# One decoder layer on one core: the order of the vector and scalar engines' work within a head pair is changed

## The chip, the cores and the metric

The kernel runs on one core of a Trainium2 chip. The metric is the device time of one execution in microseconds (us). The median of three runs of the kernel before is 933.32 us (932.67 to 934.85). Engine names are those of the profile: PE is the matrix engine, DVE the vector engine, ACT the scalar engine, POOL the gpsimd engine, SP the engine that issues most DMAs.

## The reference, cut to what matters

One decoder layer in float32 for 512 tokens and 1024 channels: an adaLN modulation computed from the condition `c`, a dilated-window attention over three head groups, mixed by their softmax denominators, an output projection, and a gated FFN with a causal convolution of width 3, then a final norm.

```python
cond = jax.nn.silu(c)
mod = cond @ w_ada[i] + b_ada[i]
sh1, sc1, g1, sh2, sc2, g2 = jnp.split(mod, 6, axis=-1)
h = modulate(x, norm_mix[i], sh1, sc1)
qkv = (h @ w_in).reshape(B, S, 3, DSW_GROUPS, DSW_HEADS, DSW_HEAD_DIM)   # 3 groups, 16 heads of 64
...                                       # per group: banded softmax(q k) v, and its log denominator
weights = jax.nn.softmax(jnp.stack(lses, axis=0), axis=0)
o = jnp.sum(weights[..., None] * jnp.stack(outs, axis=0), axis=0)
x = x + g1[:, None, :] * (o.reshape(B, S, D_MODEL) @ w_out)
h = modulate(x, norm_ffn[i], sh2, sc2)
x = x + g2[:, None, :] * conv_ffn(h, ...)
return rms_norm(x, norm_final)
```

The modulation of the later sub-layers (`cond @ w_ada`) is computed a piece at a time beside the attention.

## The kernel before, in words

Every float32 matmul is done in a split form. A weight tile `raw` is turned into a high part `wh` (ACT, `split_h`, L1398) and a low part `wl = raw - wh` (DVE, `split_l`, L1811), and PE sums three products: low times high, high times high, high times low. So every weight block goes through DMA, then ACT, then DVE, then PE, in that order.

The attention works through the 16 heads in 8 pairs. `first_pair` projects the first one; then `pair(n)` runs for n = 1 to 7. In this text "pair n" is one pass of `pair(n)`: it projects the values of pair n on PE (`half_strip`, L982 to L984, three strips), then the q and k columns of three groups g = 0, 1, 2 as `block(n, g)` (L1122), and between these the scores (L1005, L1012), the turning of probabilities (L1045) and the weighing of values (L1069) of the pair of heads that was projected before. `last_pair` follows, then the output projection and the FFN.

A `block(n, g)` is a 2x2 product in seven half-size products (a Strassen-Winograd scheme), each of 12 matmuls at L1116 to L1118, which run one after another. Its weight operands are four splits, called SUM0, DIRECT, SUM1 and LAST. SUM0 and SUM1 are sums of weight halves: POOL issues an accumulating DMA (L840, L843) and DVE adds two more tiles in `sum_pair` (L1971, L1973); only then can ACT split SUM0. The results of the products are taken out of PSUM by ACT (`copy_block`, `take_block`) and corrected by three additions on DVE (`add_block(n, g, k)`, k = 1, 2, 3, at L1984 and L1986). PE waits for these: the sixth product for addition 1, the seventh for addition 2, and the first product of the next block for addition 3, as in

```python
pe.wait_ge(block_added, 3 * i)           # block(n, g), g > 0: ahead of its first product
pe.wait_ge(block_l[SUM0], i + 1)         # ahead of the second
pe.wait_ge(block_added, 3 * i + 1)       # ahead of the sixth
pe.wait_ge(block_added, 3 * i + 2)       # ahead of the seventh
```

Other work in `pair(n)`:

- `mask_scores(n, d)` on DVE masks the scores and finds their maximum, `exponentials(n, d)` on ACT follows it.
- `mix_first` (DVE, 16 small copies and three small operations, L1927 to L1936) needs all four exponentials, `exponent_of_mix` (ACT, L1480) needs `mix_first`, `mix_second` (DVE, five small operations, L1941 to L1948) needs that, and `weigh` (L1896) needs `mix_second`.
- `read_ada(n, tiles)` on DVE accumulates one 128x512 tile of `w_ada` each (L1909). Tiles 4 to 7 need a DMA of 1 MB (`load_ada(n, 1)`, L633); the DMA after it reuses the buffer and waits for tile 7.
- `low_output(n - 1)` (DVE, L1962) forms the low part of the attention output, read only by the output projection.
- `take_group(n, 0)` (DVE, L1866) copies turned values out of PSUM.

Each engine runs its instructions strictly in the order in which the program lists them; the lists are written out by hand, one for each engine, and semaphores join them. There is no planner. SP issues the weight loads in its own fixed order. `load_block(n, 2, 1)` waits in that order until the low part of LAST of block (n, 0) is done, then come `load_ada(n + 1, 0)` and the first half of the sums of block (n, 2).

Of the kernel before, what the change touches and what calls it, by code (L numbers as in the profile page):

```python
# [81 lines left out]
def decoder_layer(nc, x, c, w_ada, b_ada, norm_mix, norm_ffn, attn_w_in, attn_w_out,  # L82
# [13 lines left out]
    with ctx:  # L96
# [15 lines left out]
        wl = tensor(ctx, "wl", [P, FRING, KT, P], F32R)  # L112
# [436 lines left out]
        def split_block(split, n, g, kind, ready, dst):  # L549

            i = block_of(n, g)
            if kind in (SUM0, SUM1):
                slot, tiles = (1, slice(0, KT)) if kind == SUM0 else (2, slice(0, KT))
                r = pair_sum[:, (0 if kind == SUM0 else 2):(2 if kind == SUM0 else 4)].rearrange("p a t n -> p (a t) n")
                came = pair_sums, 2 * i + (1 if kind == SUM0 else 2)
            else:
                at, count = block_raw(n, g, 0 if kind == DIRECT else 1)
                slot, tiles = (0, slice(0, KT)) if kind == DIRECT else (3, slice(0, HK))
                r = raw_of(at) if kind == DIRECT else raw_of(at)[:, HK:KT]
                came = raw_in[at], 16 * count  # L560
            if dst is wh:
                split(*came, r, wh[:, slot, tiles], block_slot_free(n, g, kind), ready[kind])
            else:
                split(block_h[kind], i + 1, r, wh[:, slot, tiles], wl[:, slot, tiles], ready[kind])
# [801 lines left out]
        def _(act):  # L1366
# [111 lines left out]
            def exponent_of_mix(n):  # L1478
                act.wait_ge(mix_dve, MIX_STEPS * (n - 1) + 3)
                nc.scalar.activation(mix[:, 3:5], mix[:, 1:3], ACT.Exp, scale=SCORE_SCALE).then_inc(mix_act, 1)  # L1480

            def copy_block(n, g, k):

                i = block_of(n, g)
                r, q, z = block_banks(g)
                kind, hf, bank = (("q", 0, r), ("k", 1, q), ("q", 1, r))[k - 1]
                act.wait_ge(block_prod, PRODUCTS * i + k)
                if k == 1:
                    act.wait_ge(scored, 4 * (n - 1) + (2 if g == 0 else 4))
                src, dst = half_in_order(g, kind, bank, (q_t if kind == "q" else k_t)[:, g], hf)  # L1490
                nc.scalar.activation(dst, src, ACT.Copy).then_inc(block_copied, 1)
# [30 lines left out]
            def pair(n):  # L1522

                before = strips_before(n)
                if n > 1:
                    split_v(split_h, n, 2, h_ready, wh)
                take_strip(before, "v", 0, unit_bank(0), v_t[:, n % 2])
                split_block(split_h, n, 0, SUM0, block_h, wh)
                if n == 1:
                    split_v(split_h, n, 2, h_ready, wh)  # L1530
                if n > 1:
                    high_output(n - 1)
                exponentials(n, 2)
                take_strip(before + 1, "v", 1, unit_bank(1), v_t[:, (n + 1) % 2])
                split_block(split_h, n, 0, DIRECT, block_h, wh)
                exponentials(n, 3)
                pair_low_ready(n, 0)
                split_block(split_h, n, 0, SUM1, block_h, wh)
                take_values(n)
                take_strip(before + 2, "v", 2, unit_bank(2), v_t[:, n % 2])  # L1540
                split_block(split_h, n, 0, LAST, block_h, wh)

                for k in (1, 2, 3):
                    copy_block(n, 0, k)
                split_block(split_h, n, 1, SUM0, block_h, wh)
                split_block(split_h, n, 1, DIRECT, block_h, wh)
                exponent_of_mix(n)
                pair_low_ready(n, 1)
                split_block(split_h, n, 1, SUM1, block_h, wh)
                take_block(n, 0)  # L1550
                split_block(split_h, n, 1, LAST, block_h, wh)

                for k in (1, 2, 3):
                    copy_block(n, 1, k)
                take_probs(n, 0, True)
                take_probs(n, 1, True)
                split_block(split_h, n, 2, DIRECT, block_h, wh)
                split_block(split_h, n, 2, SUM0, block_h, wh)
                pair_low_ready(n, 2)
                split_block(split_h, n, 2, SUM1, block_h, wh)  # L1560
                take_block(n, 1)
                split_block(split_h, n, 2, LAST, block_h, wh)

                copy_block(n, 2, 1)
                take_probs(n, 2, True)
                take_probs(n, 3, True)
                copy_block(n, 2, 2)
                copy_block(n, 2, 3)
                if n < PAIRS - 1:
                    split_v(split_h, n + 1, 0, h_ready, wh)  # L1570
                    split_v(split_h, n + 1, 1, h_ready, wh)
                else:
                    split_out(split_h, 0, h_ready, wh)
                    split_out(split_h, 1, h_ready, wh)
                copy_output(n)
                exponentials(n + 1, 0)
                if n == PAIRS - 1:
                    split_out(split_h, 2, h_ready, wh)
                take_block(n, 2)
                exponentials(n + 1, 1)  # L1580
                if n == PAIRS - 1:
                    high_output(n)
# [174 lines left out]
        def _(dve):  # L1757
# [279 lines left out]
            def pair(n):  # L2037

                if n > 1:
                    split_v(split_l, n, 2, l_ready, wl)  # L2040
                    read_ada(n, (3,))
                else:
                    read_ada(n, range(4))
                sum_pair(n, 0)
                split_block(split_l, n, 0, SUM0, block_l, wl)
                if n == 1:
                    split_v(split_l, n, 2, l_ready, wl)
                mask_scores(n, 2)
                mask_scores(n, 3)
                if n > 1:  # L2050
                    low_output(n - 1)
                read_ada(n, (4, 5))
                split_block(split_l, n, 0, DIRECT, block_l, wl)
                read_ada(n, (6, 7))
                split_block(split_l, n, 0, SUM1, block_l, wl)
                take_group(n, 0)
                mix_first(n, 4)
                split_block(split_l, n, 0, LAST, block_l, wl)
                sum_pair(n, 1)

                add_block(n, 0, 1)
                split_block(split_l, n, 1, SUM0, block_l, wl)
                add_block(n, 0, 2)
                split_block(split_l, n, 1, DIRECT, block_l, wl)
                add_block(n, 0, 3)
                mix_second(n)
                split_block(split_l, n, 1, SUM1, block_l, wl)
                weigh(range(4))

                split_block(split_l, n, 1, LAST, block_l, wl)  # L2070
                add_block(n, 1, 1)
                take_group(n, 2)
                take_ada(n)
                take_probs(n, 0, True)
                take_probs(n, 1, True)
                sum_pair(n, 2)
                add_block(n, 1, 2)
                split_block(split_l, n, 2, DIRECT, block_l, wl)
                add_block(n, 1, 3)
                split_block(split_l, n, 2, SUM0, block_l, wl)  # L2080
                weigh(range(4, 8))
                split_block(split_l, n, 2, SUM1, block_l, wl)

                split_block(split_l, n, 2, LAST, block_l, wl)
                take_probs(n, 2, True)
                take_probs(n, 3, True)
                add_block(n, 2, 1)
                if n < PAIRS - 1:
                    split_v(split_l, n + 1, 0, l_ready, wl)
                    split_v(split_l, n + 1, 1, l_ready, wl)  # L2090
                else:
                    split_out(split_l, 0, l_ready, wl)
                    split_out(split_l, 1, l_ready, wl)
                add_block(n, 2, 2)
                mask_scores(n + 1, 0)
                add_block(n, 2, 3)
                mask_scores(n + 1, 1)
                if n == PAIRS - 1:
                    split_out(split_l, 2, l_ready, wl)
                else:  # L2100
                    read_ada(n + 1, range(3))
                add_output(n)
                if n == PAIRS - 1:
                    low_output(n)
# [316 lines left out]
```

## Time and profile before

| | |
|---|---|
| median of three runs | 933.32 us |
| the profiled execution itself | 934.85 us |
| its span in the profile | 933.0 us |
| PE busy | 907.6 us (97%) |
| DVE busy | 684.9 us (73%) |
| ACT busy | 493.5 us (53%) |
| the chain that ended last | PE 82%, DVE 8%, DMA 4%, issue 2%, ACT 2% |

The busy times are means over stages of different kinds. The first step is to cut the span into the passes of `pair(n)`. The scores of each pair at L1012 make a good mark, as they come once per pass; they start at 165.1, 224.6 and 285.2 us for pairs 2, 3 and 4.

### The profile page before, as it was taken

The numbers are of one execution on the slowest core, as the hardware profiler recorded it, in microseconds if no ns is written. First come the engines' busy times: TensorE is split into PE (matmuls) and PEld (weight loads), VectorE is DVE, ScalarE is ACT, GpSimd is POOL, SyncE is SP. The second block draws the span as 40 slices with busy tenths as digits, with TensorE's granted clock in tenths as the row PEclk, the third lists the DMA queues.
The fourth block names the chain that finished last, engine by engine and source line by source line (L and its number), as shares of the span: only waits on it lengthen the run. The fifth ranks groups of instructions, "written<-read, shape, count | busy, mean of one in ns | idle before, by whom it ended". The sixth has DMA issues, their size and how long they took to land.

```text
span 933.0 us, 17668 instructions
## 1 busy us (share of the span) xinstructions
PE 907.6 (97%) x6569; PEld 818.6 (88%) x6569; DVE 684.9 (73%) x1420; ACT 493.5 (53%) x898; POOL 87.4 (9%) x117
## 2 busy tenths in 40 slices
PE   8999989999999999999999999999999999999995
PEld 6588789998988989989899888899999999888884
DVE  2658886878878878789697767888888888633325
ACT  6336645656556555565564555656656656432222
POOL 2000010010100001000010002402111111000000
PEclk9999999999999999999999999999999999999999
DMA  9869476666855767647664322478878875522302
GB/s 302 265 167 317 137 170 137 195 168 156 205 137 148 206 155 199 147 134 201 170 142 122 122 68 68 125 161 187 189 181 178 196 179 136 181 91 90 112 0 91
DMA packets 195487, 147.77 MB, mean 158 GB/s; under 512 B 6086, under 2 KB 172126, under 8 KB 195294
## 3 DMA queue, kind: packets, MB, share of 16 engines
q1 hardware_dynamic: 183984, 126.38, 45.4%
q0 software_dynamic: 11232, 20.45, 14.7%
q8 instruction: 41, 0.67, 0.3%
q14 instruction: 24, 0.20, 0.1%
q10 hardware_dynamic: 206, 0.08, 0.0%
HBM read 122.24 MB, written 4.19 MB: 136 GB/s over the span
## 4 chain that ended last, share of the span: by engine, by line
PE 82%; DVE 8%; DMA 4%; issue 2%; ACT 2%; POOL 1%; DVEq 0%; SPq 0%; POOLq 0%; ACTq 0%
PE bank L1291 7%; PE bank L1293 7%; PE bank L1294 7%; PE bank L1116 7%; PE bank L1117 6%; PE bank L1118 6%; PE bank L1340 4%; PE bank L1341 4%; PE bank L1342 4%; PE bank L982 4%; PE bank L984 4%; PE bank L983 4%; PE bank L1069 3%; PE bank L1045 3%; DMA raw<-in_attn_w_in 2%
## 5 line engine op out<-in xcount | busy, mean ns | idle before, releaser
L1811 DVE TENSOR_TENSOR wl<-raw,wh 128x1024 fp32r<-128x1024 f32 (+1 forms) x127 | 138.1, 1093 | 63.6 <-ACT wh L1398 62.5
L1398 ACT ACTIVATE wh<-raw 128x1024 fp32r<-128x1024 f32 (+1 forms) x127 | 121.0, 954 | 61.8 <-PE bank L1342 50.2
L1116 PE MATMUL bank<-mh,wl 128*128 128x256 f32 x336 | 96.1, 286 | 2.9 <-DVE k_t L1984 2.9
L1117 PE MATMUL bank<-mh,wh 128*128 128x256 f32 x336 | 95.1, 283 | 0.0
L1118 PE MATMUL bank<-ml,wh 128*128 128x256 f32 x336 | 94.5, 281 | 0.0
L1291 PE MATMUL bank<-th,wl 128*128 128x256 f32 x304 | 85.5, 281 | 0.9 <-ACT p_copy L1679 0.9
L1293 PE MATMUL bank<-th,wh 128*128 128x256 f32 x304 | 85.4, 281 | 0.0
L1294 PE MATMUL bank<-tl,wh 128*128 128x256 f32 x304 | 85.4, 281 | 0.0
L982 PE MATMUL bank<-hh,wl 128*128 128x512 f32 x208 | 83.1, 399 | 0.0
L1444 ACT ACTIVATE probs<-probs,nmax 128x256 f32<-128x256 f32 (+1 forms) x128 | 61.8, 485 | 39.8 <-DVE nmax L1886 39.8
L984 PE MATMUL bank<-hl,wh 128*128 128x512 f32 x208 | 81.3, 391 | 0.0
L983 PE MATMUL bank<-hh,wh 128*128 128x512 f32 x208 | 81.1, 390 | 0.0
L1116 PE MATMUL bank<-hh,wl 128*128 128x256 f32 x252 | 72.8, 289 | 3.4 <-DVE wl L1811 1.8
L1117 PE MATMUL bank<-hh,wh 128*128 128x256 f32 x252 | 71.4, 283 | 0.0
L1118 PE MATMUL bank<-hl,wh 128*128 128x256 f32 x252 | 71.3, 283 | 0.0
L1116 PEld LDWEIGHTS bank<-mh,wl 128*128 128x128 f32 x336 | 63.8, 190 | 3.3 <-issue 3.3
L1291 PE MATMUL bank<-fh,wl 128*128 128x256 f32 x228 | 64.2, 281 | 0.0
L1118 PEld LDWEIGHTS bank<-ml,wh 128*128 128x128 f32 x336 | 64.1, 191 | 0.0
L1294 PE MATMUL bank<-fl,wh 128*128 128x256 f32 x228 | 64.1, 281 | 0.0
L1293 PE MATMUL bank<-fh,wh 128*128 128x256 f32 x228 | 64.0, 281 | 0.0
L1117 PEld LDWEIGHTS bank<-mh,wh 128*128 128x128 f32 x336 | 63.8, 190 | 0.0
L1340 PE MATMUL bank<-act_h,wl 128*128 128x512 f32 x160 | 62.4, 390 | 0.0
(251 smaller groups left out, 2424.4 us busy)
## 6 DMA issues: line engine op xcount, KB each, us to landing
raw<-in_attn_w_in SPq DMA_DIRECT2D x72, 512.0 KB, 5.2
ada_raw<-in_w_ada SPq DMA_DIRECT2D x16, 1024.0 KB, 6.9
raw<-in_ffn_w_up SPq DMA_DIRECT2D x25, 512.0 KB, 4.2
pair_sum<-in_attn_w_in SPq DMA_DIRECT2D x42, 256.0 KB, 3.9
pair_sum<-raw POOLq DMA_DIRECT2D x42, 256.0 KB, 4.2
sums<-in_ffn_w_up SPq DMA_DIRECT2D x36, 256.0 KB, 3.3
raw<-in_ffn_w_down SPq DMA_DIRECT2D x17, 512.0 KB, 3.5
sums<-raw POOLq DMA_DIRECT2D x27, 256.0 KB, 4.9
```

Of the source, the lines that this page charges most:

```text
L982: nc.tensor.matmul(bank[:], wl[:, slot, t], xh[:, t], start=(t == 0), stop=False)
L983: nc.tensor.matmul(bank[:], wh[:, slot, t], xh[:, t], start=False, stop=False)
L984: last = nc.tensor.matmul(bank[:], wh[:, slot, t], xl[:, t], start=False, stop=(t == KT - 1))
L1116: nc.tensor.matmul(out, low, xh[:, t], start=(start and t == 0), stop=False, skip_group_check=True)
L1117: nc.tensor.matmul(out, high, xh[:, t], start=False, stop=False, skip_group_check=True)
L1118: last = nc.tensor.matmul(out, high, xl[:, t], start=False, stop=(stop and t == HK - 1), skip_group_check=True)
L1291: nc.tensor.matmul(bank[:, 0:HALF], low, xh[:, t], start=(fresh and t == 0), stop=False, skip_group_check=True)
L1293: nc.tensor.matmul(bank[:, 0:HALF], high, xh[:, t], start=False, stop=False, skip_group_check=True)
L1294: last = nc.tensor.matmul(bank[:, 0:HALF], high, xl[:, t], start=False, stop=(final and t == HK - 1), skip_group_check=True)
L1340: nc.tensor.matmul(y[:], wl[:, u, o], act_h[:, u], start=start, stop=False)
L1398: nc.scalar.activation(dst, src, ACT.Copy).then_inc(done, 1)
L1811: nc.vector.tensor_tensor(dst, src, high.bitcast(F32), ALU.subtract).then_inc(done, 1)
```

## The change

On ACT, `exponent_of_mix(n)` moves ahead of the SUM0 and DIRECT high splits of block (n, 1). On DVE, within the same pass, `low_output(n - 1)` and both `read_ada` calls move behind splits that they preceded, `mix_first(n, 4)` moves behind the LAST split, `sum_pair(n, 1)` moves from ahead of `add_block(n, 0, 1)` to behind it, and `mix_second(n)` moves from behind `add_block(n, 0, 3)` to ahead of it. No instruction is added or removed, and no wait is changed.

```diff
@@ ACT, pair(n)
                 for k in (1, 2, 3):
                     copy_block(n, 0, k)
+                exponent_of_mix(n)
                 split_block(split_h, n, 1, SUM0, block_h, wh)
                 split_block(split_h, n, 1, DIRECT, block_h, wh)
-                exponent_of_mix(n)
                 pair_low_ready(n, 1)
@@ DVE, pair(n)
                 mask_scores(n, 2)
                 mask_scores(n, 3)
+                split_block(split_l, n, 0, DIRECT, block_l, wl)
+                read_ada(n, (4, 5))
+                split_block(split_l, n, 0, SUM1, block_l, wl)
+                take_group(n, 0)
                 if n > 1:
                     low_output(n - 1)
-                read_ada(n, (4, 5))
-                split_block(split_l, n, 0, DIRECT, block_l, wl)
                 read_ada(n, (6, 7))
-                split_block(split_l, n, 0, SUM1, block_l, wl)
-                take_group(n, 0)
+                split_block(split_l, n, 0, LAST, block_l, wl)
+
                 mix_first(n, 4)
-                split_block(split_l, n, 0, LAST, block_l, wl)
+                add_block(n, 0, 1)
                 sum_pair(n, 1)
-
-                add_block(n, 0, 1)
                 split_block(split_l, n, 1, SUM0, block_l, wl)
                 add_block(n, 0, 2)
                 split_block(split_l, n, 1, DIRECT, block_l, wl)
+                mix_second(n)
                 add_block(n, 0, 3)
-                mix_second(n)
                 split_block(split_l, n, 1, SUM1, block_l, wl)
                 weigh(range(4))
```

## Rows read from the trace of the kernel before

**Rows 1.** The page: busy us of each engine (share of the span), instructions.
```profile
PE 907.6 (97%) x6569; PEld 818.6 (88%) x6569; DVE 684.9 (73%) x1420; ACT 493.5 (53%) x898; POOL 87.4 (9%) x117
```
**Rows 2.** Stretches: length, busy us (instructions) of each engine, clock, DMA; pairs 1 to 3.
```profile
98.00:165.10 67.10, 61.43 (x472) 55.89 (x468) 51.11 (x125) 36.19 (x72) 5.11 (x6) 0.97 0.63 157
165.10:224.60 59.50, 59.50 (x481) 54.96 (x480) 49.33 (x124) 34.33 (x70) 5.12 (x6) 1.00 0.66 168
224.60:285.20 60.60, 59.75 (x481) 55.02 (x480) 49.40 (x124) 34.35 (x70) 5.12 (x6) 1.00 0.63 166
```
**Rows 3.** Timeline of PE, pair 2: start us, us; seventh product, next block's first.
```profile
184.86 0.28 PE L1116 MATMUL bank<-mh,wl 128*128 128x256 f32 x1
...
186.28 0.28 PE L1116 MATMUL bank<-hh,wl 128*128 128x256 f32 x1
```
**Rows 4.** Timeline of DVE, pair 2, in brackets the idle time before.
```profile
169.41 0.68 DVE L1962 TENSOR_TENSOR ol<-o_sum,oh 128x512 fp32r<-128x512 f32 x1
170.02 1.53 DVE L1909 SCALAR_TENSOR_TENSOR acc<-ada_raw,cond,acc 128x512 f32<-128x512 f32 x2
...
174.59 1.22 DVE L1811 TENSOR_TENSOR wl<-pair_sum,wh 128x1024 fp32r<-128x1024 f32 x1 [0.24 <-ACT wh L1398]
...
176.33 2.79 DVE L1927 COPY swap<-stat 32x8 f32<-32x8 f32 x16
...
179.55 0.69 DVE L1811 TENSOR_TENSOR wl<-raw,wh 128x512 fp32r<-128x512 f32 x1
180.15 0.68 DVE L1971 TENSOR_TENSOR pair_sum<-pair_sum,raw 128x512 f32<-128x512 f32 x1
...
182.21 0.64 DVE L1986 TENSOR_TENSOR q_t<-bank,q_t 128x256 f32<-128x256 f32 x1 [0.65 <-PE bank L1118]
182.76 1.22 DVE L1811 TENSOR_TENSOR wl<-pair_sum,wh 128x1024 fp32r<-128x1024 f32 x1
183.89 0.42 DVE L1984 SCALAR_TENSOR_TENSOR k_t<-bank,k_t 128x256 f32<-128x256 f32 x1
...
185.36 0.65 DVE L1986 TENSOR_TENSOR q_t<-bank,q_t 128x256 f32<-128x256 f32 x1
185.91 0.17 DVE L1941 TENSOR_TENSOR mix<-stat,mix 128x16 f32<-128x16 f32 x1
...
186.91 1.22 DVE L1811 TENSOR_TENSOR wl<-pair_sum,wh 128x1024 fp32r<-128x1024 f32 x1
...
192.18 0.62 DVE L1986 TENSOR_TENSOR q_t<-bank,q_t 128x256 f32<-128x256 f32 x1 [1.48 <-PE bank L1118]
```
**Rows 5.** Timeline of ACT, pair 2: high parts of DIRECT (block 0) and SUM0 (block 1).
```profile
170.59 1.05 ACT L1398 ACTIVATE wh<-raw 128x1024 fp32r<-128x1024 f32 x1
...
181.22 1.09 ACT L1398 ACTIVATE wh<-pair_sum 128x1024 fp32r<-128x1024 f32 x1
```
**Rows 6.** Timeline of PE, pair 1: the products that start late.
```profile
111.04 0.39 PE L1116 MATMUL bank<-hh,wl 128*128 128x256 f32 x1 [1.85 <-DVE wl L1811]
...
119.89 0.39 PE L1116 MATMUL bank<-hh,wl 128*128 128x256 f32 x1 [1.48 <-DVE q_t L1986]
...
123.13 0.36 PE L1116 MATMUL bank<-hh,wl 128*128 128x256 f32 x1
...
136.43 0.36 PE L1116 MATMUL bank<-mh,wl 128*128 128x256 f32 x1 [2.05 <-DVE k_t L1984]
```
**Rows 7.** Timeline of DVE, pair 1.
```profile
108.32 1.54 DVE L1909 SCALAR_TENSOR_TENSOR acc<-ada_raw,cond,acc 128x512 f32<-128x512 f32 x2 [3.70 <-DMA ada_raw<-in_w_ada]
...
122.35 0.64 DVE L1986 TENSOR_TENSOR q_t<-bank,q_t 128x256 f32<-128x256 f32 x1
...
134.35 0.69 DVE L1971 TENSOR_TENSOR pair_sum<-pair_sum,raw 128x512 f32<-128x512 f32 x1 [2.25 <-DMA pair_sum<-raw]
```
**Rows 8.** Timeline of SP's DMA issues, pair 1: the k weights of block (1, 2).
```profile
118.02 0.37 SPq L630 DMA_DIRECT2D raw<-in_attn_w_in  x1
```
**Rows 9.** Stretch in pair 1, behind PE's third idle time: columns as in rows 2.
```profile
136.70:140.10 3.40, 3.40 (x18) 3.40 (x17) 3.40 (x8) 1.39 (x3) 0.00 (x0) 0.51 0.00 0
```

## The prediction

> **What bounds the kernel now.** I read the page first: PE is busy for 97% of the span [rows 1]. That mean hides where PE waits, so next I cut the span at the scores of each pair. Pair 2 takes 59.50 us and PE is busy for all of it; pairs 4 to 7 show the same. Pair 3 takes 60.60 and pair 1 takes 67.10, with PE at a granted clock of 0.97 there [rows 2]. So in six of the seven passes PE sets the time and DVE (49.3 of 59.5 us busy) is covered, but not by much. What matters is how close DVE comes to PE at each point where PE waits for it. The timelines of PE and DVE show that. In pair 2, addition 2 of block (2, 0) starts at 183.89 and ends 0.42 later, at 184.31, and PE needs it at 184.86. Addition 3 runs 185.36 to 186.01 and PE needs it at 186.28 [rows 3, 4]. The margins are 0.55 and 0.27 us. All the moved code lies on DVE's way to these two additions.
>
> **The steady pair, on pair 2's times.** DVE starts an operation a little before the one ahead has ended, so I price each by the distance to the next start. From rows 4: low_output 0.61, one pair of ada tiles about 1.45, mix_first 3.22 (176.33 to 179.55), LAST split 0.60, addition 1 0.55, a 1024-wide split 1.13 (182.76 to 183.89), addition 2 0.34 (its 0.42 less an overlap of 0.08 as between SUM0's split and it), mix_second 1.00 (185.91 to 186.91), SUM1 split with take_group 1.74.
>
> First, the new head. The masks end at 169.41. DIRECT's low split now comes first, but its high part is made on ACT from 170.59 to 171.64 [rows 5], behind exponentials that do not move. DVE stands idle for 2.26 us that low_output and the first two ada tiles filled before. DIRECT runs 171.67 to 172.81, two ada tiles to 174.3, and SUM1 starts at 174.59 as before, held by ACT again [rows 4]. SUM1 and take_group end at 176.33. Now low_output (to 176.94) and ada tiles 6 and 7 (to 178.39) still have to be done, then LAST (to 178.99) and mix_first (to 182.21). Addition 1 starts at 182.21: the same time as before, since PE's product held it before [rows 4]. But sum_pair, which was finished by then (it began at 180.15), is not even started.
>
> Second, SUM0. sum_pair's first addition runs from 182.76 to 183.45. Only then can ACT make the high part of SUM0, which it began at 181.22 before [rows 5]: 183.48 to 184.54. The low part follows on DVE at 184.58 and blocks its queue until 185.71. Addition 2 is queued behind it and runs 185.71 to 186.13. PE wanted it at 184.86, so its seventh product starts some 1.3 us late.
>
> Third, addition 3. Behind addition 2 stand DIRECT (186.05 to 187.18) and, new, mix_second (to 188.18). DIRECT's high part follows SUM0's on ACT and is done by 185.5. Addition 3 runs 188.18 to 188.83. From the end of an addition to PE's start it took 0.14 us in pair 1 (122.35 + 0.64 = 122.99, then 123.13) [rows 6, 7]. PE starts the next block at 188.97 instead of 186.28: 2.69 late. The first matmuls after a wait are longer, 0.36 against 0.28 [rows 3, 6], which makes 2.75 us. The first delay lies inside this one (186.2 plus a product of 1.42, the step between rows 3, is 187.6), so they are not added. The lag lies between nothing and 0.15, which makes 2.55 to 2.8.
>
> Does it come back later in the pass? No: behind this point DVE has idle time (1.48 us ahead of the next addition 1 [rows 4]) and PE has none, so PE runs from there as before, 2.75 us later. weigh, the next consumer, shifts by less than PE does. In the next pass everything starts from PE's scores again, so each of pairs 2 to 7 pays: 6 x 2.75 = 16.5 us.
>
> ACT's edit: exponent_of_mix needs mix_first's end, 182.3, and takes 0.2; ACT would wait until 183.48 for sum_pair anyway. It costs nothing. Without that cover (if sum_pair had stayed ahead) it would hold SUM0's split for up to 1.1 us. DMAs: SP's load_block(n, 2, 1) waits for LAST's low part, which starts 1.16 us earlier than before (178.39 instead of 179.55). The next ada load waits for tile 7, done 4.1 us later than before but still ahead of LAST, so it is not held up. POOL's queue only follows these. Pair 3's extra 1.10 us [rows 2] hangs on such a transfer, as in pair 1 below; it gets 1.1 us earlier while PE gets 2.75 later, so that loss goes: -1.1.
>
> **Pair 1.** It has three holes: 1.85, 1.48 and 2.05 us [rows 6]. The first is DIRECT's low part, queued behind ada tiles whose DMA held DVE for 3.70 us until 108.32 [rows 7]. With DIRECT first it is done by 107.8, and PE starts the block at 109.1. DVE goes on from 108.32: two ada tiles to 109.77, SUM1 and take_group to 111.50, two ada tiles to 112.95, LAST to 113.55, mix_first to 116.77, addition 1 to 117.4. PE wants this at 109.1 + 5 x 1.42 = 116.2 and starts at 117.4 (before, 119.89). From there the steady chain repeats: sum_pair at 117.3, SUM0 on ACT 118.0 to 119.1, low part to 120.2, addition 2 to 120.65, DIRECT to 121.7, mix_second to 122.7, addition 3 to 123.35, PE at 123.5. Before it was 123.13 [rows 6], so 0.35 of loss and all gain is given back. What remains is the third hole, where a transfer was 2.25 us late [rows 7]. The load behind it was issued at 118.02 [rows 8], when LAST was done; now that is at 113.6. So the wait should go, and with it the lower clock behind it. From the first product of block 1 to the next scores pair 2 takes 224.6 - 186.3 = 38.3 and pair 1 took 165.1 - 123.1 = 42.0. Pair 1: +0.35 - 3.65 = -3.3 us (bounds: +0.4 if the third hole stays, -3.6).
>
> **Sum.** 16.5 - 1.1 - 3.3 = +12.1 us on the profiled execution's 934.85 (span 933.0 and 1.85 around it): 947.0. The median of the runs is 1.5 lower, and I cannot see whether pair 3's late transfer was in those too. Median plus 12.1 is 945.4; plus 13.2, if it was not, 946.5. I take 946.2.
>
> **The clock.** After the 2.05 us hole PE's granted clock was 0.51 for the next 3.4 us [rows 9], its 1.2 GHz level. Pair 1 lost 3.65 us against 2.05 of hole, so the low clock cost about 1.6. After the holes of 1.85 and 1.48 us PE went on at its full rate. The new holes are 1.3 and 1.3 us with one product between them, 2.6 in sum within about 4 us. Each is shorter than any that was followed by a fall, the sum is longer. The bounds are nothing and 1.6 per pair, 11.2 over seven; I take nothing, as each hole is nearest to the 1.48 row, and leave room for a few falls. The Trainium skill, "TensorE: Matmul & The Clock Gate", section "HAM oscillation — how this bites in real kernels", describes a loop that loses its clock anew in every iteration at a recurring wait. By that rule the time is rival one's. The fall in pair 1 agrees with it, its first two holes do not.
>
> **Rivals.**
> 1. PE's clock falls in most pairs. For: rows 9, and two holes close together. Against: two holes of 1.85 and 1.48 without a fall. Time: 946.2 + 7 x 1.6 = 957. Chance 0.12.
> 2. The delay is halved, because only addition 2's lateness of 1.3 us counts, for example if mix_second overlaps PE better than I count. For: DVE's starts overlap by about 0.1. Against: PE's wait for addition 3 stands in the code. Time: 933.3 + 6 x 1.33 - 4.4 = 937. Chance 0.05.
> 3. It comes out faster: DVE's idle time (10 us of each 59.5) covers the moved sum_pair, and only the late transfers go. Place: addition 2 of block (n, 0); it decides where that addition ends before 184.86, on pair 2's times, for which SUM0's split would have to start 1.3 us sooner. Price: -3.3 - 1.1 = -4.4, so 928.9. Against it is the count above, row by row. Chance 0.03.
>
> **Numbers.** The forecast has 0.80. Its own range is 943 to 949: the lag bounds are worth -1.2 and +0.3, pair 1's bounds -0.3 and +3.7. For clock falls in up to three or four pairs I reach up to 952. The rest is left out above and below. A change of 0.2% is about what a measurement of this kernel can tell. Slower by more than that: 0.80 + 0.12 + 0.05 less a little for surprises, 0.95; faster 0.03, same 0.02.
>
> **What would show it.** In the profile of the changed kernel, pairs 2 to 7 take about 62.2 us each instead of 59.5. DVE idles 2.3 us for ACT ahead of DIRECT's low part of block 0. PE shows two new waits per pair: at the seventh product of block 0 on addition 2 (L1984) and at the first product of block 1 on addition 3 (L1986). ACT's SUM0 split waits for L1971. In pair 1 the holes of 1.85 and 2.05 are gone. A period near 59.5 in pairs 4 to 7 would prove me wrong, as would one near 64, which means the clock.

## The result

The changed kernel takes 947.46 us (median; 946.78 to 948.07 in four timed runs) against 933.0 us (931.78 to 934.85) for the kernel before. It is slower by 14.5 us: ratio 1.0153, 95% interval 1.0134 to 1.0173. The forecast was 946.2 in a range of 943 to 952, with slower at 0.95.

The profiled execution took 945.77 us, with a span of 944.0. The page hardly shows where the time went. Its first lines:

```profile
span 944.0 us, 17661 instructions
## 1 busy us (share of the span) xinstructions
PE 907.9 (96%) x6569; PEld 817.3 (87%) x6569; DVE 685.7 (73%) x1420; ACT 493.6 (52%) x898; POOL 87.4 (9%) x117
```

The busy times of [rows 1] are the same within 1 us. So no work got slower, and all of it is waiting. Cut at the scores (L1012) the profile does show it. These are the stretches for pairs 1 to 4 of the changed kernel, with the columns of [rows 2]:

```profile
96.70:160.50 63.80, 60.46 (x481) 55.27 (x480) 51.34 (x126) 36.06 (x72) 5.11 (x6) 1.00 0.63 165
160.50:222.80 62.30, 59.96 (x480) 55.08 (x480) 49.39 (x124) 34.42 (x70) 5.13 (x6) 1.00 0.62 161
222.80:285.10 62.30, 59.94 (x480) 55.05 (x480) 49.40 (x124) 34.42 (x70) 5.28 (x6) 1.00 0.60 161
285.10:347.50 62.40, 59.99 (x480) 55.10 (x481) 49.50 (x124) 34.42 (x70) 5.15 (x6) 1.00 0.61 160
```

Pairs that took 59.50 now take 62.3 to 62.4. Pair 3 has lost the extra 1.10 us it had in [rows 2]. PE's waits over the whole span name the place (us in total, times, longest):

```profile
PE bank L1116 <- DVE k_t L1984: 9.9, 7, 1.7
PE bank L1116 <- DVE q_t L1986: 7.6, 8, 1.0
```

There is one wait for addition 2 (L1984) and one for addition 3 (L1986) in each of the seven passes, and one wait for addition 1 in pair 1. Pair 2 in detail is the answer to [rows 3]. PE's timeline of the changed kernel, the seventh product of block (2, 0) and the first of block (2, 1):

```profile
181.71 0.36 PE L1116 MATMUL bank<-mh,wl 128*128 128x256 f32 x1 [1.34 <-DVE k_t L1984]
...
184.36 0.36 PE L1116 MATMUL bank<-hh,wl 128*128 128x256 f32 x1 [0.99 <-DVE q_t L1986]
```

And DVE's timeline of the same stretch, to be read against [rows 4]:

```profile
167.02 1.23 DVE L1811 TENSOR_TENSOR wl<-raw,wh 128x1024 fp32r<-128x1024 f32 x1 [2.17 <-ACT wh L1398]
...
174.33 2.90 DVE L1927 COPY swap<-stat 32x8 f32<-32x8 f32 x16
...
177.65 0.63 DVE L1986 TENSOR_TENSOR q_t<-bank,q_t 128x256 f32<-128x256 f32 x1
178.19 0.68 DVE L1971 TENSOR_TENSOR pair_sum<-pair_sum,raw 128x512 f32<-128x512 f32 x1
178.91 0.69 DVE L1973 TENSOR_TENSOR pair_sum<-raw,pair_sum 128x512 f32<-128x512 f32 x1
180.00 1.23 DVE L1811 TENSOR_TENSOR wl<-pair_sum,wh 128x1024 fp32r<-128x1024 f32 x1 [0.41 <-ACT wh L1398]
181.15 0.42 DVE L1984 SCALAR_TENSOR_TENSOR k_t<-bank,k_t 128x256 f32<-128x256 f32 x1
181.48 1.21 DVE L1811 TENSOR_TENSOR wl<-raw,wh 128x1024 fp32r<-128x1024 f32 x1
182.61 0.17 DVE L1941 TENSOR_TENSOR mix<-stat,mix 128x16 f32<-128x16 f32 x1
...
183.60 0.61 DVE L1986 TENSOR_TENSOR q_t<-bank,q_t 128x256 f32<-128x256 f32 x1
```

ACT's high part of SUM0 between the two, held by the first addition of sum_pair:

```profile
178.90 1.06 ACT L1398 ACTIVATE wh<-pair_sum 128x1024 fp32r<-128x1024 f32 x1 [0.91 <-DVE pair_sum L1971]
```

All of the forecast's chain is there. DVE idles 2.17 us for ACT where other work stood before. mix_first ends at addition 1's start. sum_pair comes behind that, ACT needs its result, and DVE idles another 0.41 us for ACT's high part. Addition 2 ends at 181.57 and PE goes on at 181.71; addition 3 ends at 184.21 and PE goes on at 184.36. Pair 2's scores start 4.65 us earlier than in the kernel before. With that added, PE starts the seventh product 1.50 us later than in [rows 3] and the next block 2.73 us later.

### The profile page after: what moved, and what is told of

Read it like the earlier page. It is cut to its first block, busy times and chain, and to the rows that moved or that the text cites. A ratio compares the mean times of both kernels' runs of the same rounds, so it can differ in the third digit from the quotient of the medians.

```text
span 944.0 us, 17661 instructions
## 1 busy us (share of the span) xinstructions
PE 907.9 (96%) x6569; PEld 817.3 (87%) x6569; DVE 685.7 (73%) x1420; ACT 493.6 (52%) x898; POOL 87.4 (9%) x117
## 4 chain that ended last, share of the span: by engine, by line
PE 83%; DVE 9%; ACT 4%; issue 2%; POOL 1%; DVEq 0%; ACTq 0%; POOLq 0%
PE bank L1291 7%; PE bank L1293 7%; PE bank L1294 7%; PE bank L1116 6%; PE bank L1117 6%; PE bank L1118 6%; PE bank L982 4%; PE bank L984 4%; PE bank L983 4%; PE bank L1340 4%; PE bank L1342 4%; PE bank L1341 4%; PE bank L1069 3%; PE bank L1045 3%; DVE wl L1811 2%
## 5 line engine op out<-in xcount | busy, mean ns | idle before, releaser
L1398 ACT ACTIVATE wh<-raw 128x1024 fp32r<-128x1024 f32 (+1 forms) x127 | 120.9, 953 | 61.3 <-PE bank L1342 50.2
L1444 ACT ACTIVATE probs<-probs,nmax 128x256 f32<-128x256 f32 (+1 forms) x128 | 61.8, 485 | 39.8 <-DVE nmax L1886 39.8
L1116 PEld LDWEIGHTS bank<-mh,wl 128*128 128x128 f32 x336 | 63.4, 189 | 11.3 <-issue 11.1
L1117 PEld LDWEIGHTS bank<-mh,wh 128*128 128x128 f32 x336 | 63.4, 189 | 0.0
L1340 PE MATMUL bank<-act_h,wl 128*128 128x512 f32 x160 | 62.4, 390 | 0.0
```

The costliest lines, as they stand in the source:

```text
L1116: nc.tensor.matmul(out, low, xh[:, t], start=(start and t == 0), stop=False, skip_group_check=True)
L1117: nc.tensor.matmul(out, high, xh[:, t], start=False, stop=False, skip_group_check=True)
L1340: nc.tensor.matmul(y[:], wl[:, u, o], act_h[:, u], start=start, stop=False)
L1398: nc.scalar.activation(dst, src, ACT.Copy).then_inc(done, 1)
```

## The experiments

Pair times below are from scores to scores in each run's profile. The kernel before was timed beside each group; its medians there were 931.8, 932.9, 932.8 and 933.1 us.

| run | pair 2 | pair 3 | pair 4 | median us | ratio to before (95%) |
|---|---|---|---|---|---|
| before | 59.5 | 60.6 | 59.5 | 933.0 | |
| changed | 62.3 | 62.3 | 62.4 | 947.5 | 1.0153 (1.0134 to 1.0173) |
| changed, again | 62.4 | 62.3 | 62.3 | 947.2 | 1.0149 (1.0131 to 1.0167) |
| e1: sum_pair alone | 61.2 | 61.2 | 61.2 | 942.5 | 1.0102 (1.0085 to 1.0119) |
| e2: mix_second alone | 60.9 | 60.4 | 60.4 | 937.0 | 1.0042 (1.0026 to 1.0059) |
| e3: head alone | 60.7 | 60.8 | 60.9 | 937.7 | 1.0057 (1.0038 to 1.0076) |
| e4: ACT's move alone | 59.5 | 60.6 | 59.5 | 931.9 | 1.0001 (0.9986 to 1.0017) |
| e5: changed, mix_second back | 61.3 | 61.4 | 61.4 | 941.0 | 1.0083 (1.0064 to 1.0102) |
| e6: changed, sum_pair back | 61.7 | 61.7 | 61.8 | 943.2 | 1.0110 (1.0094 to 1.0126) |
| e7: changed, ACT's move back | 62.3 | 62.3 | 62.3 | 947.0 | 1.0148 (1.0131 to 1.0165) |

My theory A was that the cost is a chain through DVE's queue: sum_pair, SUM0's high part on ACT, its low part, additions 2 and 3. Rival B put all of it on DVE's idle time for ACT at DIRECT, as that is what the eye falls on first. Rival C blamed ACT's edit.

**One part at a time.** Run e1:

```diff
-                sum_pair(n, 1)
-
                 add_block(n, 0, 1)
+                sum_pair(n, 1)
```

> The kernel before with one move alone: sum_pair(n, 1) behind add_block(n, 0, 1). Theory A (the cost is the chain sum_pair, SUM0 high on ACT, SUM0 low, additions 2 and 3): SUM0's high part starts at 183.5 instead of 181.2 on pair 2's times, addition 3 ends at 187.8 instead of 186.0, and each of pairs 2 to 7 takes 61.3 us instead of 59.5 (+1.8). Pair 3's late transfer goes (-1.1), pair 1 gains or loses under 2. Time about +8 to +10 us, 941 to 943. Rival B (the cost is DVE's idle time for ACT, as DIRECT comes first): this run has no such idle time, pairs stay at 59.5 and the time at 933.

The pairs take 61.2 us, +1.7. Rival B falls with it: this kernel has no idle time at DIRECT and loses 1.7 us per pair all the same. The median is 10.7 us above that of the kernel before beside it, a little over the 8 to 10 expected. (The profiled execution, 946.9 us, was the slowest of the five; some 3 us of that lie behind the attention.) PE's timeline of this run, pair 2, where addition 2 is late as in the changed kernel (1.34):

```profile
186.16 0.36 PE L1116 MATMUL bank<-mh,wl 128*128 128x256 f32 x1 [1.24 <-DVE k_t L1984]
```

Run e2:

```diff
-                add_block(n, 0, 3)
                 mix_second(n)
+                add_block(n, 0, 3)
```

> The kernel before with one move alone: mix_second(n) ahead of add_block(n, 0, 3). Theory A: addition 3 starts 1.0 us later, its margin to PE is 0.27 us or less, and each of pairs 2 to 7 takes 60.4 us (+0.9); addition 2 is in time and PE has one new wait per pair, on L1986. Total about +3.5 to +5 us, 937 to 938. Rival B (DVE idle for ACT): 59.5 per pair and 933.

It is +0.9 per pair, with PE's wait on addition 3 alone (0.66 us at 185.26). Pair 2 took 60.9, as a late transfer (0.5 us) came in pair 2 instead of pair 3. The median is 5.2 us above that of the kernel before beside it. mix_second is 1.0 us of work, and 0.9 of it reaches the end, so the margin ahead of addition 3 was worth about 0.1 and not the 0.27 us that the two rows seemed to show (below).

Run e3, the head alone (`sum_pair` still ahead of addition 1):

```diff
-                if n > 1:
-                    low_output(n - 1)
-                read_ada(n, (4, 5))
                 split_block(split_l, n, 0, DIRECT, block_l, wl)
-                read_ada(n, (6, 7))
+                read_ada(n, (4, 5))
                 split_block(split_l, n, 0, SUM1, block_l, wl)
                 take_group(n, 0)
-                mix_first(n, 4)
+                if n > 1:
+                    low_output(n - 1)
+                read_ada(n, (6, 7))
                 split_block(split_l, n, 0, LAST, block_l, wl)
+                mix_first(n, 4)
                 sum_pair(n, 1)
```

> The kernel before with the head alone reordered: DIRECT first, LAST ahead of mix_first, and so on; sum_pair stays ahead of addition 1, mix_second and ACT's order as before. Theory A: sum_pair runs 182.2 to 183.5 on pair 2's times and now holds up addition 1 itself; PE waits 0.8 us at its sixth product, a little at the seventh, and for addition 3, 1.3 us in all: 60.8 us per pair in pairs 2 to 7. Pair 1 gains about 4.7 us and pair 3's late transfer goes, so the total is +1 to +3 us, 934 to 936. Rival B (DVE's idle time for ACT carries the whole cost): 62.3 per pair and 943 or more.

The pairs are as expected, 60.7 to 60.9, so DVE's 2.17 us of idle time costs 1.3 us at most; the rest was slack. The total came out higher than expected, 937.7 against 934 to 936, and 5.9 us above the kernel before beside it. The profiled executions differ by only 2.7 us (937.54 against 934.85), inside the expected 1 to 3. The miss is in pair 1. The 4.7 us of gain were counted from the one profile of the kernel before, whose pair 1 was long (see e4), and this run's pair 1 gained 3.2 us even on that one (64.6 against 67.8 from scores to scores). In it addition 1 was late by 2.52 us, and PE then ran at half its clock:

```profile
118.53 0.49 PE L1116 MATMUL bank<-hh,wl 128*128 128x256 f32 x1 [2.52 <-DVE q_t L1986]
```

The stretch behind it in the same run, in the columns of [rows 9], with a granted clock of 0.57 on average:

```profile
118.50:122.50 4.00, 3.97 (x20) 3.97 (x21) 3.60 (x8) 0.90 (x2) 0.00 (x0) 0.57 0.92 241
```

Run e4, ACT's exponent ahead of the two splits and nothing else:

> The kernel before with ACT's move alone: exponent_of_mix(n) ahead of the SUM0 and DIRECT high splits of block (n, 1). Theory A: mix_first is done at 179.6, before ACT gets there, so SUM0's high part starts 0.1 us later and nothing waits: 59.5 us per pair, 933. Rival B says the same; rival C (ACT's new wait holds the SUM0 split): over 60 us per pair.

No difference, and rival C falls. As this run's DVE order is that of before, it is also a second look at the old order, which turned out useful. Its pairs 2 and 3:

```profile
162.70:222.20 59.50, 59.50 (x481) 54.97 (x480) 49.38 (x124) 34.22 (x70) 5.14 (x6) 1.00 0.66 169
222.20:282.80 60.60, 59.76 (x481) 55.03 (x480) 49.48 (x124) 34.22 (x70) 5.14 (x6) 1.00 0.65 166
```

Pair 3's 1.1 us came back in a second execution, so it is no accident of one run. It does not come in every execution of that order, though: e8 to e11 below keep it in pairs 2 to 7, and their late transfer comes in pair 2 (e8, e11) or in no pair at all (e9, e10). Pair 1 was 2.1 us shorter here than in the profile of before, 65.7 against 67.8 us.

**One part taken back.** The changed kernel again, beside the next three:

> The changed kernel once more, on the chip of the next three. Theory A: pairs 2 to 6 at 62.3 to 62.4 us as before (scores to scores), pair 7's at +2.8. Two profiled executions of the old DVE order had pair 1 ending at 165.1 and 162.7 us, so pair 1 is what varies; of the changed kernel I expect its end between 160 and 162.5, and no late transfer in any pair. Time 945 to 948.

Measured as expected: 62.2 to 62.4 per pair, and pair 1 ended at 160.75.

Run e5:

```diff
-                mix_second(n)
                 add_block(n, 0, 3)
+                mix_second(n)
```

> The changed kernel with mix_second(n) back behind add_block(n, 0, 3). Theory A (additions 2 and 3 are one chain with five small operations in it): each of pairs 2 to 7 is 1.0 us shorter than in the changed kernel, 61.3 us; PE's wait for addition 2 stays at 1.3 to 1.4 us, its wait for addition 3 falls from 1.0 to nearly nothing. Total 6 to 7 us less than the changed kernel, 939 to 941. Rival B (DVE's idle time for ACT): no difference to the changed kernel.

The pairs are 61.3 to 61.4, 1.0 us shorter, and the time is 6.2 us below that of the changed kernel. In pair 2 PE waits 1.33 us for addition 2 and has no listed wait for addition 3. There is a short one all the same. Addition 3 ends at 183.58 and the next block starts 0.14 later, just behind the end of the last matmul of the seventh product. DVE's row, then PE's:

```profile
182.95 0.63 DVE L1986 TENSOR_TENSOR q_t<-bank,q_t 128x256 f32<-128x256 f32 x1
```
```profile
183.42 0.28 PE L1118 MATMUL bank<-ml,wh 128*128 128x256 f32 x1
183.72 0.36 PE L1116 MATMUL bank<-hh,wl 128*128 128x256 f32 x1
```

Matmuls without a break start 0.12 us apart and take 0.28, so a delay of up to 0.16 us leaves no idle time in the profile. The listed waits therefore add up to less than a pass grows.

Run e6:

```diff
-                add_block(n, 0, 1)
                 sum_pair(n, 1)
+                add_block(n, 0, 1)
```

> The changed kernel with sum_pair(n, 1) back ahead of add_block(n, 0, 1). Theory A: mix_first now ends at 182.2 on pair 2's times, sum_pair holds addition 1 until 183.5, PE waits for additions 1, 2 and 3, and the last is the old margin plus mix_second: 61.7 to 61.8 us for each of pairs 2 to 6 against 62.3 to 62.4 in the changed kernel. Total 3 to 4 us less than the changed kernel, 943 to 944. If the three DVE edits were additive by their runs alone (+1.3 for the head, +0.9 for mix_second) it would be 61.7 as well; if the slack of 0.27 us was counted twice, 61.9.

Measured 61.7 to 61.8 and 943.2; PE's listed waits per pair are 0.6 to 0.7 us for addition 1 and 1.0 for addition 3, none for addition 2. sum_pair's move is worth 1.7 us per pair on the old order (e1) and only 0.6 on the new one (62.35 less 61.75), because the new head has already eaten the slack that sum_pair stood in.

Run e7, ACT's move undone:

> The changed kernel with ACT's move undone: exponent_of_mix(n) behind SUM0 and DIRECT again. Theory A: ACT's wait for mix_first lay inside its wait for sum_pair, but the exponent now comes only after two splits of 1 us each, at about 185.5 on pair 2's times, and mix_second stands ahead of addition 3 and starts at 187.2: still in time. So 62.3 to 62.4 us per pair, no difference. Rival C (ACT's edit carries part of the cost): below 62 us. Rival D (the ACT edit is what the DVE edit needs): above 62.5.

No difference in the pairs or the time.

No run takes the head back and keeps the two other moves. By the runs alone it adds 2.8 - 1.7 - 0.9 = 0.2 us to them. By the rows it is 0.1: with the 4.65 us added, addition 1 starts at 182.30 in the changed kernel, against 182.21 in [rows 4].

**Pair 1 by itself, and a version that beats both.** In pair 1 the new order does help: it takes 63.7 and 63.9 us from scores to scores in the two profiles of the changed kernel, against 67.8 (before) and 65.7 (e4). Run e8 has the changed DVE order for n == 1 only:

```diff
+                if n == 1:
+                    ...        # the changed order, DIRECT to add_block(n, 0, 3)
+                else:
+                    ...        # the order of before
```

> The changed DVE order in pair 1 alone, the order of before in pairs 2 to 7 and on ACT. Theory A: pair 1 takes 63.5 to 65 us from scores to scores, as in the changed kernel's two profiles (63.7 and about 64), against 65.8 to 67.1 in the order of before; pairs 2 to 7 take 59.5, with or without one late transfer of 1 us. Time 1.5 to 3 us less than before, 930 to 931.5. Rival: pair 1's gain is given back by a late transfer in pair 2 or 3, and the time is that of before.

930.0 us, ratio 0.9973 (0.9961 to 0.9985). Pair 1 took 63.8 us. One late transfer of 0.9 us came in pair 2, so the rival saw something real, but it took only part of the gain.

Run e9 gives pair 1 an order of its own, with mix_first and mix_second out of the way of the additions:

```diff
+                if n == 1:
+                    split_block(split_l, n, 0, DIRECT, block_l, wl)
+                    read_ada(n, (4, 5))
+                    split_block(split_l, n, 0, SUM1, block_l, wl)
+                    take_group(n, 0)
+                    read_ada(n, (6, 7))
+                    split_block(split_l, n, 0, LAST, block_l, wl)
+                    sum_pair(n, 1)
+                    add_block(n, 0, 1)
+                    split_block(split_l, n, 1, SUM0, block_l, wl)
+                    add_block(n, 0, 2)
+                    split_block(split_l, n, 1, DIRECT, block_l, wl)
+                    add_block(n, 0, 3)
+                    mix_first(n, 4)
+                    split_block(split_l, n, 1, SUM1, block_l, wl)
+                    mix_second(n)
+                else:
+                    ...        # the order of before
```

On ACT, `exponent_of_mix(1)` goes behind `copy_block(1, 1, 2)`.

> The kernel before, with another order in pair 1 alone: DIRECT first as in the changed kernel, LAST early, sum_pair ahead of addition 1, and mix_first, its exponent and mix_second behind addition 3. Pairs 2 to 7 keep the order of before. Theory A: PE's waits at the sixth and seventh product and at block 1 go in pair 1, at most 1 us is left where weigh comes late; pair 1's scores-to-scores time is 60 to 61.5 us against 65.8 and more in the old order. Pairs 2 to 7 at 59.5 with one late transfer of 1 us in pair 2 or 3. Time 4 to 6 us less than before, 926 to 928. Rival E (pair 1 is bound by its transfers): PE waits for the transfer of block (1, 2) all the longer, and the gain is under 2 us.

My expectation fell: 933.0 us, ratio 1.0003 (0.9986 to 1.0020). Pair 1 took 66.6 us. All listed waits for additions had gone, and one new hole took their place. PE's timeline, then ACT's:

```profile
124.25 0.55 PE L1116 MATMUL bank<-mh,wl 128*128 128x256 f32 x1 [3.75 <-ACT k_t L1497]
```
```profile
122.77 1.06 ACT L1398 ACTIVATE wh<-pair_sum 128x1024 fp32r<-128x1024 f32 x1 [6.82 <-DMA pair_sum<-raw]
123.73 0.37 ACT L1497 ACTIVATE k_t<-bank 128x256 f32<-128x256 f32 x1
```

ACT waited 6.82 us for the transfer behind SUM1, and `take_block(1, 0)`, which PE needs first and which needs no transfer, stood behind it in the queue. The clock fell too, to 0.51 over the next 6.1 us. Rival E had the right size of gain, under 2 us, though the late transfer was one of block (1, 1) and not of block (1, 2). The old order had hidden it: there the same high part started at 121.70 and PE came to block (1, 1) at 123.13. So in run e10 ACT's order in pair 1 is changed, and weigh goes ahead of SUM1's low part on DVE:

```diff
+                if n == 1:
+                    take_block(n, 0)
+                    split_block(split_h, n, 1, LAST, block_h, wh)
+                    copy_block(n, 1, 1)
+                    copy_block(n, 1, 2)
+                    exponent_of_mix(n)
+                    pair_low_ready(n, 1)
+                    split_block(split_h, n, 1, SUM1, block_h, wh)
+                    copy_block(n, 1, 3)
+                else:
+                    ...        # the order of before
```

> As e9_first_pair_new, with ACT's order in pair 1 changed too: take_block(1, 0), LAST's split and the first two copies of block (1, 1) stand ahead of the SUM1 split, which waits for the late transfer (122.7 us in e9), and weigh stands ahead of SUM1's low part on DVE. Theory A: the 3.75 us hole and the low clock behind it (some 3 us more) go; PE may wait up to 1 us at the probabilities or for SUM1. Pair 1 takes 60 to 61.5 us from scores to scores. Time 926 to 928, which beats the kernel before by 0.5 to 0.7%. Rival: the next transfer (block (1, 2)) binds instead and half of it is lost, 930.

929.0 us, ratio 0.9965 (0.9951 to 0.9978). The hole of 3.75 us is gone, but pair 1 took 63.4 us, not 60 to 61.5, and the median is above the 926 to 928 expected. sum_pair(1, 2) did not wait for its transfer in this run, so the rival's mechanism is not what was left. A wait of 2.28 us is left, for addition 2 of block (1, 1), with sum_pair(1, 2) ahead of it on DVE. It is the same kind of queue again:

```profile
132.70 0.36 PE L1116 MATMUL bank<-mh,wl 128*128 128x256 f32 x1 [2.28 <-DVE k_t L1995]
```

Run e11 moves that too, in pair 1:

```diff
+                if n == 1:
+                    add_block(n, 1, 2)
+                    split_block(split_l, n, 2, DIRECT, block_l, wl)
+                    add_block(n, 1, 3)
+                    sum_pair(n, 2)
+                    weigh(range(4, 8))
+                    split_block(split_l, n, 2, SUM0, block_l, wl)
+                else:
+                    ...        # the order of before
```

> As e10_first_pair_act, with one more exchange in pair 1 alone: sum_pair(1, 2) and SUM0's low part of block (1, 2) go behind additions 2 and 3 of block (1, 1), and weigh(4..7) ahead of that low part. Theory A: the 2.28 us PE still waited at 132.7 us in e10 (addition 2 of block (1, 1), queued behind sum_pair(1, 2)) shrinks to under 1 us, and SUM0, needed only behind 3.6 us of other PE work, is in time. Pair 1 takes 61.5 to 62.5 us instead of 63.4, the time is 927 to 928.5. Rival: the transfer of the second sum of block (1, 2), which landed at 134.4 us in e10, binds next, and pair 1 stays at 63 or more, 929.

927.2 us, ratio 0.9935 (0.9917 to 0.9953), with PE's wait down to 0.94. Its stretches for pairs 1 to 3 (the first is cut half a us ahead of the scores, which start at 97.15; pair 1 took 61.7):

```profile
96.60:158.90 62.30, 60.86 (x483) 55.39 (x481) 52.55 (x128) 36.10 (x75) 5.12 (x6) 1.00 0.64 169
158.90:219.30 60.40, 59.72 (x480) 54.99 (x480) 49.37 (x124) 34.43 (x70) 5.12 (x6) 1.00 0.65 166
219.30:278.80 59.50, 59.50 (x481) 54.97 (x480) 49.43 (x124) 34.36 (x70) 5.13 (x6) 1.00 0.67 168
```

This beats both kernels, by 0.65% and 2.1%. Nearly all of it is in pair 1, where there was something to gain.

## Why the prediction was right or wrong

**The steady pair.** The steps came out one by one. Addition 1 was not late (by 0.1 us at most) and additions 2 and 3 were. PE started the seventh product 1.50 us late and the next block 2.73 late (forecast: some 1.3, and 2.69). DVE idled 2.17 for ACT (2.26). The six passes together grew by 2.83 us each (forecast 2.75): from the scores of pair 2 to those of the last pair it is 528.37 - 160.47 = 367.9 us against 352.0, and with the 1.1 that left pair 3, (15.9 + 1.1) / 6. The runs that take one part away or do one part alone give the same sizes that counting along the rows gave: e1 +1.7 (1.8 expected), e2 +0.9 (0.9), e3 +1.3 (1.3), e5 -1.0 (-1.0), e6 61.75 (61.7 to 61.8). One reading was wrong without harm: pairs 4 to 7 do not all take 59.50 us. Pair 7 took 53.4 before and 56.2 in the changed kernel, so "about 62.2" does not hold for it; its loss, 2.8, is that of the others.

One point under it was a little off. I called the margin ahead of addition 3 0.27 us, from its end to PE's start. Addition 3 ends at 184.21 in the changed kernel and PE starts at 184.36, so 0.15 of any such gap is the handing over, and only 0.1 was real slack. e2 shows the same. The 2.75 had that lag in it, from pair 1's row. The range is less well founded than the forecast: its own terms, -1.5 and +4.0 on 946.2, give 944.7 to 950.2 and not 943 to 949.

**Pair 3.** The credit of 1.1 us holds for the profiled executions. DVE's row in pair 3 of the kernel before shows the late transfer:

```profile
255.73 0.69 DVE L1971 TENSOR_TENSOR pair_sum<-pair_sum,raw 128x512 f32<-128x512 f32 x1 [1.05 <-DMA pair_sum<-raw]
```

The changed kernel has none in pairs 2 to 7, in either of its two profiles, while the old order had it in both of its own (before and e4). e1 lost it too, with LAST where it was, so PE's being 1.7 us later is enough for that. It is the transfer's time against PE's, not the number of the pair: with pair 1 in another order it came in pair 2 (e8, e11) or not at all (e9, e10). How many of the timed runs of the kernel before had it, nothing shows.

**Pair 1 was mis-sized as a term for the median.** I credited 3.3 us, all from the third hole and the low clock behind it. Against the profiled execution of before it is 165.12 - 160.47 = 4.65 us, of which some 0.6 is a start that came earlier (97.3 to 96.7). That leaves 4.1: pair 1 is 67.8 us from scores to scores before and 63.7 after (the 67.10 of [rows 2] is cut 0.75 late). The third hole went as forecast. The part ahead of it was forecast as a loss of 0.35 and was a gain of 0.5, as block (1, 1) started at 122.06, or 122.6 with the 0.6 added, against 123.5 forecast and 123.13 before. The chain had been counted from 108.32, when DVE got its first ada tile. In the changed kernel that transfer was issued and landed sooner, and DVE had the tile at 106.89, or 107.5. But the old order does not always have that third hole. In e4 pair 1 has PE holes of 0.62, 2.01 and 0.63 us and ends at 162.71, 2.4 us sooner than in the profile I read. In the execution I read, the kernel before was at 934.85, the slowest of its four runs; the changed kernel's profiled execution was its fastest. So in these profiled executions the loss is 10.9 us (12.1 forecast), and in medians 14.5. With the second profile of each order (e4, 932.18; the changed kernel again, 947.02) it is anything from 10.9 to 14.8. My sum for the median (12.1 or 13.2 on 933.3) had a term in it that half belonged to one execution. That is the likely reason why 946.2 was low by 1.3; the timed runs have no profile that could show it. That it was low by no more than 1.3 is in part luck: pair 1's gain was too small for the execution it was read from (3.3 against 4.1) and too large for the other (2.0 against e4).

**Rivals.** The clock did not fall in any of the changed kernel's pairs. The granted clock stands at 1.00 in each stretch above, so rival 1's 11 us did not come. The Trainium skill, "TensorE: Matmul & The Clock Gate", section "HAM oscillation — how this bites in real kernels", describes a loop that waits for a DMA in every iteration and loses its clock each time. This trace shows waits of 1.3 to 1.7 us and 1.0 us, two to a pass, in seven passes, and no loss of the clock. Rival 2 (only addition 2's lateness counts) is what e5 built, and there it is +1.8 to 1.9 per pair and not 1.33. By the starts in its rows, DIRECT's low part behind addition 2 makes up the rest: addition 3 still stands behind it, and PE starts the next block 0.14 us after addition 3 has ended. Rival 3 (DVE's idle time covers it) failed at the place it named: addition 2 ended 1.3 us too late. DVE has 12.9 us of idle time in each such pair (62.3 less 49.4), but only 0.41 of it listed between mix_first and addition 3.

## What to carry to other kernels

Between engines that each work through a fixed list, what matters is not how busy an engine is but how long its list is between one thing it needs and the next thing it owes. Here two 0.7 us additions moved behind another put an ACT split and a DVE split into the line ahead of an item PE was waiting for. This cost 1.7 us in each pass (e1), although DVE had been idle a sixth of the time. Price a reorder by walking the list of each engine with starts from the trace, and price a one-off stretch such as the first pass from more than one execution.

## What the runs showed of the hardware

The length of a hole in PE's work does not decide alone whether the clock falls. It fell to its 1.2 GHz level behind holes of 1.82 (e2), 2.01 (e4), 2.05 (before), 2.19 (e6), 2.52 (e3) and 3.75 us (e9). It did not fall behind 1.85 (before), 2.28 (e10), or 3.05 us (e1). The two sides of it, first the stretch behind the 1.82 us hole in e2, with a clock of 0.64:

```profile
111.40:115.60 4.20, 4.18 (x24) 4.18 (x25) 4.08 (x11) 0.64 (x1) 0.00 (x0) 0.64 0.81 191
```

And the stretch behind the 3.05 us hole in e1, at 1.00:

```profile
112.70:116.10 3.40, 3.37 (x28) 3.37 (x29) 3.35 (x6) 0.89 (x2) 0.00 (x0) 1.00 0.92 216
```

The 24 matmuls of the first stretch took 4.2 us, the 28 of the second 3.4 us. What decides between the two was not tried.
